# A two-block transformer kernel: the forget gate's product cut in two and moved, operand lows reordered, two weight conversions moved to GpSimd, two output blocks computed jointly

### What does this kernel compute?

```python
def second_block(x, norm1, w_in, forget_bias, rel_bias, w_branch_a, w_branch_b,
              w_out, norm2, w_up, w_down, final_norm):
    for l in range(DEPTH):
        h = rms_norm(x, norm1[l])
        proj = h @ w_in[l]
        qa, ka, va, fa, qc, kc, vc, gates = jnp.split(proj, SPLITS, axis=-1)
        log_f = jax.nn.log_sigmoid((fa + forget_bias[l]).astype(jnp.float32))
        log_f = log_f.transpose(0, 2, 1)
        o_a = from_heads(forgetting_attention(to_heads(qa, H_FOX), to_heads(ka, H_FOX),
                                              to_heads(va, H_FOX), log_f))
        o_b = from_heads(chunk_band_attention(to_heads(qc, H_CHK), to_heads(kc, H_CHK),
                                              to_heads(vc, H_CHK), rel_bias[l]))
        g_a, g_b = jnp.split(jax.nn.sigmoid(gates), N_BRANCH, axis=-1)
        merged = g_a * (o_a @ w_branch_a[l]) + g_b * (o_b @ w_branch_b[l])
        x = x + merged @ w_out[l]
        h2 = rms_norm(x, norm2[l])
        x = x + jnp.square(jax.nn.relu(h2 @ w_up[l])) @ w_down[l]
    return rms_norm(x, final_norm)
```

### What was edited?

The forget gate's product is cut into its token halves: half 0 goes between the two parts of the first early gate block, half 1 between blocks 6 and 4, 5, 7 of the first gate group. Its weights lie in a corner of `Gh` instead of a weight slot. The dense products there rotate over four PSUM banks instead of three; the first gate group begins with block 3, which gets a bank and an eviction of its own. The lows of the gate operands are made in the order in which the blocks use them, as a stream of VectorE's own, and the lows of two weights move to GpSimd. The first two blocks of the product with `w_out` run jointly: steps 0 to 5 of both, then 6 and 7 of both, each with the low operand last. The costs that the model gives to the small forget steps change, too.

```diff
+        fw = Gh[:, 0, 3, 0:128].rearrange("p (k c) -> p k c", k=8)
...
+                elif what == ("fg",):
+                    take_raw(job)
+                    CONVERTED.append(job)
...
-        JOBS2 = [((kd, 0), (0,), False) for kd in "qkv"] + [(("gate", i), (0,), False) for i in (n_plain, 0, 1)]
-        JOBS2 += [(("gate", i), (1,), True) for i in (0, 1)] + [((kd, 0), (1,), False) for kd in "qkv"]
-        JOBS2 += [(("fg",), both, False)]
-        DENSE2, early = [], [("ga", 0, 1), ("ga", 0, 2)]
-        for x, job, half in project(JOBS2):
-            DENSE2 += [(y, job, half) for y in (early if x[:2] == ("gate", n_plain) else (x,))]
-        occupy([x for x, _, _ in DENSE2 if x not in early], D3, n_dense)
+        JOBS2 = [((kd, 0), (0,), False) for kd in "qkv"] + [(("gate", n_plain), (0,), False), (("fg",), (0,), False)]
+        JOBS2 += [(("gate", i), (0,), False) for i in (0, 1)] + [(("gate", i), (1,), True) for i in (0, 1)]
+        JOBS2 += [((kd, 0), (1,), False) for kd in "qkv"] + [(("fg",), (1,), True)]
+        early = [("ga", 0, 1), ("ga", 0, 2)]
+        DENSE2 = project(JOBS2)
+        i = [x[:2] for x, _, _ in DENSE2].index(("gate", n_plain))
+        job = DENSE2.pop(i)[1]
+        DENSE2.insert(i, (early[0], job, 0))
+        DENSE2.insert([x for x, _, _ in DENSE2].index(("fg", 0)) + 1, (early[1], job, 0))
+        occupy([x for x, _, _ in DENSE2 if x not in early], D3 + ("T1",), n_dense + 1)
...
-            add_group(("ga", g), g + 1, ALL, dict.fromkeys(which, 4), UP_SLOTS, dict.fromkeys(which, ("pga", g)), 3)
-        w_next[0] = half_next[0] // 2
+            add_group(("ga", g), g + 1, ALL if g else EARLY, dict.fromkeys(which, 4), UP_SLOTS, dict.fromkeys(which, ("pga", g)), 3)
+        w_next[0] = (half_next[0] + 1) // 2
...
+            elif x[:2] == ("w2", "fg"):
+                w.wait_ge(*at("dve_residual", 0, 3))
...
+        LATE_ON_POOL = (("w2", "gate", n_plain, 0), ("w2", "gate", 0, 0))
...
-            def product(x, ks, high, low, operand_high, operand_low, ready, cost=227, out=None, begin=True, late=()):
+            def product(x, ks, high, low, operand_high, operand_low, ready, cost=227, out=None, begin=True, parts=(0, 1, 2)):
 
                 free_bank(x)
                 into = psum[bank[x]][:, :] if out is None else out
-                todo = [(n, k) for n in range(3) for k in ks if k not in late]
-                todo += [(n, k) for n in range(3) for k in late]
+                todo = [(n, k) for n in parts for k in ks]
...
-                for item in DENSE2:
+                *most, forget, turn = DENSE2
+                for item in most:
                     yield from project(*item)
-                for g in range(n_gate_groups):
+                yield from blocks(("ga", 0), (3,))
+                yield from project(*turn)
+                yield from blocks(("ga", 0), (6,))
+                yield from project(*forget)
+                yield from blocks(("ga", 0), (4, 5, 7))
+                for g in range(1, n_gate_groups):
                     yield from blocks(("ga", g))
...
-                for x, job, half in WO2:
-                    yield from whole(x, job, half, "m", late=(6, 7) if x[1:] == (0, 0) else ())
+                for ks in (range(6), (6, 7)):
+                    for x, job, half in WO2[:2]:
+                        yield from whole(x, job, half, "m", ks, 0 in ks, (0, 2, 1))
+                for x, job, half in WO2[2:]:
+                    yield from whole(x, job, half, "m")
...
+            def blocks(label, some=range(1, 8)):
 
                 for p, begin, kn, where, _ in group[label]:
                     x = label + (p,)
+                    if p not in some:
+                        continue
...
-                yield 80
+                yield Shared(200)
...
+                    if g == 0 and p in (6, 5):
+                        y = label + (3,)
+                        if p == 6:
+                            also(("clear",) + y, "dve_evac", y, "first")
+                            w.wait_ge(*at("dve_evac", x))
+                            w.wait_ge(*at("dense", *y))
+                            e.tensor_tensor(u2, psum[bank[y]][:, :], u2, ALU.add).then_inc(*raised("dve_evac", y, "first"))
+                        else:
+                            also(("clear",) + x, "dve_evac", y)
+                            w.wait_ge(*at("dve_evac", y, "first"))
+                            e.tensor_tensor(u2, b, u2, ALU.add).then_inc(*raised("dve_evac", y))
+                        yield dve(H)
...
-                    if x not in ON_POOL:
+                    if x not in ON_POOL + LATE_ON_POOL:
...
-                    for name in ("T2", "T3", "T1", "T4"):
-                        half, j = OA_PLACE[name]
-                        high, low = ga_slots[name]
+
+            def gate_operand_lows():
+                for name in ("T2", "T3", "T1", "T4"):
+                    half, j = OA_PLACE[name]
+                    high, low = ga_slots[name]
+                    for k in range(4):
                         w.wait_ge(*at("act_gsums", name, k))
                         w.wait_ge(*at("dve_gsums", "T4", k))
-                        also(("ga_lo", name, k), "dve_gsums", name, k, "low")
-                        e.tensor_tensor(low[:, k, :], x[half, j], high[:, k, :].bitcast(F32), ALU.subtract).then_inc(
-                            *raised("dve_gsums", name, k, "low"))
+                        also(("ga_lo", name, k), "dve_glows", name, k)
+                        e.tensor_tensor(low[:, k, :], xb[:, half, k + 4 * j, :], high[:, k, :].bitcast(F32), ALU.subtract
+                                        ).then_inc(*raised("dve_glows", name, k))
                         yield dve_shared(H)
...
+                for half in both:
+                    x = ("fg", half)
+                    w.wait_ge(*at("dense", *x))
+                    w.wait_ge(*at("added", "x1", 1, 7))
+                    also(("clear",) + x, "act_squares", x)
+                    e.copy(fT[half], psum[bank[x]][0:16, :]).then_inc(*raised("act_squares", x))
+                    yield act(H)
...
-                    elif kind == "fg":
-                        w.wait_ge(*at("dense", *x))
-                        w.wait_ge(*at("added", "x1", 1, 7))
-                        also(("clear",) + x, "act_evac", x)
-                        e.copy(fT[half], psum[bank[x]][0:16, :]).then_inc(*raised("act_evac", x))
-                        yield act(H)
...
-                for p in [p for p, *_ in group[label]] if g else (2, 6, 7, 5, 4, 3):
+                for p in [p for p, *_ in group[label]] if g else (2, 5, 3, 4):
...
-                for k in range(4):
-                    for name in ("T2", "T3", "T1", "T4"):
-                        half, j = OA_PLACE[name]
+                for name in ("T2", "T3", "T1", "T4"):
+                    half, j = OA_PLACE[name]
+                    for k in range(4):
                         w.wait_ge(*at("dve_gsums", name, k))
                         w.wait_ge(*at("dve_residual", 1, 7))
+                        if (name, k) == ("T1", 3):
+                            w.wait_ge(*at("dense", "fg", 1))
...
+                for x in LATE_ON_POOL:
+                    yield from weights(x)
```

More of the change, by code:

```diff
@@ L617, in two_block_kernel @@
             add_group(label, n2 + 1, ALL, dict.fromkeys(UP_SLOTS, 2), UP_SLOTS, dict.fromkeys(UP_SLOTS, ("pba", n2)), 3)
-        w_next = half_next[0] // 2
+        w_next = (half_next[0] + 1) // 2
         n_dense = 0
@@ L641, in two_block_kernel @@
         occupy([x for x, _, _ in UP0], D3, n_dense)
-        half_next[0] = 0
+        half_next[0] = w_next % 2 * 2
         raw_tenant[3] = ("n", "x2")
@@ L662, in two_block_kernel @@
             if n2 == 0:
-                w_next = half_next[0] // 2 % 2
+                w_next = (half_next[0] + 1) // 2 % 2
                 raw_next[0] = raw_next[0] % 4 % 3
@@ L934, in conversion @@
                 src = Wr[:, raw[x], 0:64].rearrange("p (k c) -> p k c", k=8)
-                dst = Wh[:, slot[x], 0:128].rearrange("p (k c) -> p k c", k=8)
-                return src, dst[:, :, 0:8], dst[:, :, 8:16], 64
+                return src, fw[:, :, 0:8], fw[:, :, 8:16], 64
             if x in FIRST:
@@ L1048, in product, with whole @@
                     yield cost * len(todo[i:i + 4])
-            def whole(x, job, half, of, ks=range(8), late=(), begin=True):
+            def whole(x, job, half, of, ks=range(8), begin=True, parts=(0, 1, 2)):
                 s = slot[job]
@@ L1059, in whole @@
                 yield from product(x, ks, lambda k: Wh[:, s, k * 128:k * 128 + 128], lambda k: Wl[:, s, k * 128:k * 128 + 128],
-                                   lambda k: high[:, half, k, :], lambda k: low[:, half, k, :], ready, late=late, begin=begin)
+                                   lambda k: high[:, half, k, :], lambda k: low[:, half, k, :], ready, begin=begin, parts=parts)
```

(23 more changed lines are left out.)

### Where does the old version spend its time?

One profiled execution on the slowest core, in us unless ns is written; L12 is line 12 of the kernel. 1 busy time (PEld: TensorE's weight loads), 2 busy tenths in 40 slices (PEclk: granted clock), 3 DMA queues, 4 the chain that ended last, 5 costly groups with the idle time before them and its releaser, 6 DMA issues.

```text
span 1813.5 us, 25135 instructions
## 1 busy us (share of the span) xinstructions
PE 1788.7 (99%) x8847; PEld 1499.9 (83%) x8847; DVE 1354.4 (75%) x2570; ACT 857.7 (47%) x1660; POOL 471.1 (26%) x432
## 2 busy tenths in 40 slices
PE   9999999999999999999999999999999999999998
PEld 7888778876888888888888877888888888888887
DVE  7698574897455877778878897697767777777777
ACT  6687133545334665556656443353223234334334
POOL 1110010002330000023222143015656645223223
PEclk9999999999999999999999999999999999999999
DMA  5101412432332221122216337434444477546333
GB/s 213 47 24 36 146 41 99 137 127 94 110 111 99 74 62 52 59 87 78 79 48 215 100 107 238 141 115 136 149 156 163 152 257 293 183 147 237 107 124 132
DMA packets 82700, 225.57 MB, mean 124 GB/s; under 512 B 8784, under 2 KB 16272, under 8 KB 79504
## 3 DMA queue, kind: packets, MB, share of 16 engines
q1 hardware_dynamic: 82160, 223.58, 36.8%
q10 hardware_dynamic: 416, 0.39, 0.1%
HBM read 161.52 MB, written 52.99 MB: 118 GB/s over the span
## 4 chain that ended last, share of the span: by engine, by line
PE 87%; DVE 8%; ACT 3%; issue 2%; POOL 0%; DMA 0%; DVEq 0%; SPq 0%; POOLq 0%; ACTq 0%
PE D L1043 54%; PE S L1043 14%; PE T L1043 6%; PE PV L1397 4%; PE T L1363 3%; PE S L1335 2%; PE S L1336 2%; PE D L1084 1%; DVE SPs L1604 1%; ACT SPs L2398 1%; DVE acc L1426 1%; DVE xe L2202 0%; DVE Wl L2104 0%; DVE C L1698 0%; PE D L1105 0%
## 5 line engine op out<-in xcount | busy, mean ns | idle before, releaser
L1043 PE MATMUL D<-Hh,Wh 128*128 128x512 f32 x1076 | 287.6, 399 | 1.8 <-ACT Wh L2672 1.2
L1043 PE MATMUL D<-Hh,Wl 128*128 128x512 f32 x1076 | 282.5, 393 | 0.0
L2672 ACT CAST Wh<-Wr 128x1024 fp32r<-128x1024 f32 (+2 forms) x187 | 151.6, 811 | 270.3 <-PE D L1043 208.4
L1043 PE MATMUL D<-Hl,Wh 128*128 128x512 f32 x1076 | 279.4, 392 | 0.0
L1043 PEld LDWEIGHTS D<-Hh,Wh 128*128 128x128 f32 x1076 | 197.8, 189 | 43.7 <-issue 3.4
L1043 PEld LDWEIGHTS D<-Hl,Wh 128*128 128x128 f32 x1076 | 199.1, 188 | 39.1
L1043 PEld LDWEIGHTS D<-Hh,Wl 128*128 128x128 f32 x1076 | 198.0, 188 | 38.1
L2104 DVE TENSOR_TENSOR Wl<-Wr,Wh 128x1024 fp32r<-128x1024 f32 (+2 forms) x181 | 185.8, 1027 | 42.8 <-ACT Wh L2672 42.2
L2672 ACT CAST Wh<-Sx 128x512 fp32r<-128x512 f32 (+1 forms) x120 | 70.5, 592 | 143.2 <-PE D L1043 74.7
L2410 ACT ACTIVATE SP<-SP,sm 128x640 f32<-128x640 f32 (+7 forms) x128 | 94.5, 738 | 64.9 <-DVE sm L1637 64.4
L2104 DVE TENSOR_TENSOR Wl<-Sx,Wh 128x512 fp32r<-128x512 f32 (+1 forms) x120 | 104.2, 878 | 23.9 <-ACT Wh L2672 23.4
(11 more groups left out here) (377 smaller groups left out, 3642.6 us busy)
## 6 DMA issues: line engine op xcount, KB each, us to landing
Wr<-w SPq DMA_DIRECT2D x62, 512.0 KB, 3.4
f_scratch<-xe SPq DMA_DIRECT2D x28, 768.0 KB, 4.9
Wr<-wdn SPq DMA_DIRECT2D x34, 512.0 KB, 4.4
Wr<-wo SPq DMA_DIRECT2D x32, 512.0 KB, 3.4
Wr<-wup SPq DMA_DIRECT2D x27, 512.0 KB, 3.9
T<-f_scratch SPq DMA_DIRECT2D x11, 1024.0 KB, 6.2
Hl<-f_scratch SPq DMA_DIRECT2D x10, 1024.0 KB, 6.4
K<-K SPq DMA_DIRECT2D x32, 256.0 KB, 3.3
```

The costliest lines, as they stand in the source:

```text
L1043: m = e.matmul(into, (low if n == 2 else high)(k), (operand_low if n == 1 else operand_high)(k), start=begin and (n, k) == todo[0], stop=( ...
L2672: e.copy(high, src).then_inc(*raised("act_weights", x))
```

### How fast was the old version?

| | |
|---|---|
| time, median of three runs | 1816.09 us (1815.35 to 1816.82) |
| profiled execution, its time | 1815.28 us |
| profiled execution, its span | 1813.5 us |
| TensorE busy (matmul) | 1788.7 us, 99% |
| VectorE busy | 1354.4 us, 75% |
| ScalarE busy | 857.7 us, 47% |
| GpSimd busy | 471.1 us, 26% |
| chain that ended last, by engine | TensorE 87%, VectorE 8%, ScalarE 3%, issue 2% |

### What happened to the run time?

New time over old: 0.9939, so faster.

The changed kernel takes 1806.01 us (median of four, 1803.20 to 1806.98) beside 1815.72 us for the kernel before; the ratio is 0.9939, 95% interval 0.9926 to 0.9951: faster by 0.6%. Timed a second time it took 1803.87 us beside 1817.48 us, ratio 0.9928 (0.9912 to 0.9944). The span of the profiled execution went from 1813.5 to 1804.4 us.

What follows compares the result with a forecast made beforehand. TensorE was taken as the limit, busy nearly all the time, so only its idle gaps and the half-clock products after them could be won. The terms 4.5 + 1.2 + 2 = 7.7 us gave 1808.4 us, range 1804.5 to 1813.0.

Steps and rivals of the forecast that it cites:

- turn from the norm to the gates: Between norm and gate products: TensorE's waits and slowed products there total 7.9 us, of which 4.5 were counted as won.
- the first place: Between 376 and 390 us: TensorE idles 2.24 us; the forget gate's first half goes there, with VectorE nearly full.
- the second place: Before 439.65 us: TensorE waits 2.56 us for VectorE's eviction of a gate block; the forget gate's second half goes there.
- the slow products: Eight products at half clock after each of two TensorE waits near the gates: 1.37 and 1.78 us more than normal.
- filler: Forget gate's product halves, run where TensorE idles around 380 us and before 439.65 us; part of the 4.5 us counted.
- the relief of VectorE: Before the gates: two weight conversions move to GpSimd and lows not needed yet go behind; part of the 4.5 us.
- the slot: Projection at 568.93 us: forget weights leaving the rotation turn its parity, so the 1.19 us wait goes; counted 1.2.
- The joint output blocks: Before the output product: eighteen second-block products run before the last two operands are needed; about 2 of 3.39 us go.
- The rival: GpSimd's two conversions come late and slow VectorE, operand waits grow, kernel takes 1818 us; chance of slower 0.07.

### Why was the prediction right?

The forecast was 1808.4 us, a gain of 7.7; measured were 1806.01 us, a gain of 9.7, and 13.6 in a second timing. The main cause is the one forecast: at the turn from the norm to the gates TensorE's waits of 2.24 us around 380 us (the first place) and 2.56 us before 439.65 us (the second place) went away, and the slow products behind them. The stretch from the first early gate product to the projections behind the gates fell from 193.9 to 185.1 us, in both profiles of the changed kernel. At the first place this took the two means that the forecast named together, the forget gate's product as filler and the relief of VectorE. With the product whole again and all else changed, the stretch took 7.7 us more and the kernel 1811.83 us, 5.8 and 8.0 above the changed kernel's two timings; with the relief undone and the filler kept, the stretch took 6.2 us more and the kernel 1807.68 us. The two costs exceed the gain of 8.8 us when added, and how it divides between the two stays open.

That the total came so close is in part luck: up to the output blocks 14.0 us were won, 6.3 more than counted, and 4.9 were lost behind them, which the sum didn't hold.

- **Turn from the norm to the gates: counted 4.5 us of 7.9 to be had; measured 7.6.** The stretch fell by 8.8 us, with the 1.2 of the slot. This is the term that was mis-sized. The forecast let part of the wait move on since VectorE was full (12.74 of 14 us). But with the relief undone VectorE was as busy there as with it (11.64 and 11.67 us), and yet TensorE waited 2.90 us at the first place for the early gate's weight low: what counted was which step stood in VectorE's queue, not how full it was. Without the filler the wait there was 3.36 us, of which some 2 us (an estimate) come from an addition on VectorE that took 2.71 us instead of 0.68 beside GpSimd's weight low.
- **Most of the second place's wait did not need the filler.** The forecast put the second half of the forget product into the 2.56 us before 439.65 us. Without the filler only 0.78 us came back. In the kernel before the eviction stood behind three steps of the forget gate's chain on VectorE that took 2.6 us beside GpSimd; in the kernel without the filler the three took 0.64 us and were over in time. Which part of the change brought this was not tried alone.
- **The slow products: counted 1.37 us at the first place and 1.78 at the second.** Where they fall is in part chance: in the kernel before with only the output blocks changed, the same waits at the first place left the granted clock at 1.00 (0.88 in the kernel before) and eight products took 2.10 us instead of 3.48, while twelve instead of eight were slow at the second place.
- **The slot: counted 1.2 us, because the forget weights leave the rotation of slots.** The wait did hang on the slot, but not for that reason: with those weights still outside and only the rounding of the slot count put back, the wait came again, 1.19 us. It is the rounding up, which the change also brought, that frees the slot. The time didn't rise (1805.18 us), since that kernel lost less in the down projection; a worth in the time isn't shown.
- **The joint output blocks: counted 2 us of 3.4; measured 3.95 in the stretch**, with these blocks alone on the kernel before as with the whole change, and 3.8 us in the time when alone (1813.69 beside 1817.48). The forecast left part of the idle time standing because VectorE must still finish and the third block's weights come later. It didn't hold: eighteen products of the second block cover what the last operands still need, and the third block's weights came in time, with no wait at either. Undone in the changed kernel they cost 4.4 us in the stretch, but the time is only 1.4 and 3.5 us above the two timings (1807.40 us), since less was lost later.
- **Not in the sum, won:** 1.4 us in the first 40 us, in code that the change doesn't touch. The kernel orders its steps by a model, and new steps and costs far behind gave the first norm another place in VectorE's queue: TensorE waited 1.74 us for the result of its first half, and the same in the kernel before with the joint blocks alone; in the changed kernel it doesn't wait there, and 0.27 us for the second half's.
- **Not in the sum, lost:** 4.9 us behind the output blocks, 4.5 in a second profile. Six profiles with the changed kernel's early order lost 2.0 to 4.9 us there, the two with the old one 0 and 0.7. That the changed early part brings the loss is argued from these eight profiles, not shown. Of the 4.9 us in the first profile 3.1 are waits of TensorE for operands, and of the 4.5 in the second 2.3; the longest, 1.71 to 1.92 us instead of 0.42 in four of the six, follows a 1 MB transfer that landed after 7.7 to 7.9 us instead of 4.7 to 5.2. Why it does, with nearly the same order of the engines behind that place, stays open: the lead of a kernel doesn't order the losses (2.0 us at a lead of 9.9, 4.4 at 6.8).
- **The rival, that GpSimd's two conversions come late and slow VectorE**, made no wait of TensorE in the changed kernel: the first was done at 371.87 us and the product that reads it ran at 375.32 without a wait. But it isn't void: without the filler VectorE's addition of 2.71 us beside the second conversion lies on the chain to TensorE's wait of 3.36 us.

The one new wait, 1.01 us at 449.05 us, came with the change. With the filler undone 0.51 us of it stayed, so it is only in part the filler's. ScalarE's timeline in the changed kernel:

```profile
442.87 1.28 ACT L2371 ACT_TABLE_LOAD   x1
...
444.44 1.28 ACT L2674 ACT_TABLE_LOAD   x1
...
448.41 0.59 ACT L2663 COPY tg<-D 128x512 f32<-128x512 f32 x1 [1.42 <-DMA gate_scratch<-tg]
```

The forget gate's logarithm now falls between two of the gates' activations, so ScalarE loads tables twice in a row, 2.56 us, and the gate's store and the bank's eviction follow late. The kernel before loads twice there as well, but 7.6 us apart (440.57 and 448.17 us), and has no such wait.

### What carries over to other kernels?

A product that nobody waits for yet can fill a place where TensorE waits for a chain on another engine: cut it to the size of each gap, and check that what stands just ahead of it in the queue doesn't wait itself (here a weight low in VectorE's queue, 2.90 us). Before a wait is filled, look at what the engine that ends it did just before: at the second place the eviction stood behind small steps that took 1.22 and 1.14 us instead of 0.23 and 0.19. Where a product's last operands come late, run the early contraction steps of two outputs first. Read a gain at landmarks along the whole trace: of 14.0 us won up to the output blocks 9.1 reached the end.

### What did the runs show of the hardware?

- A GpSimd subtraction of 128x1024 took 2.42 us where VectorE took 1.22, and 2.99 when VectorE ran an addition of two tiles of on-chip memory (0.68 us) beside it. The other way round, VectorE's addition of 0.68 us took 2.71 when such a subtraction had begun 0.20 us before it, and ended 0.55 us behind that. The Trainium skill, "SBUF — State Buffer", section "SBUF: two separate sides", says that the two engines share a pair of ports under an exclusive lock, which a VectorE instruction with two inputs in that memory takes as well; the 2.99 and the 2.71 us agree with it. The first norm's step of 128x4 on GpSimd took 1.39 us in one order of VectorE's steps and 3.13 in another that puts a weight low of 1.22 us beside it; VectorE was busy in both, so what held it longer isn't shown.
- The same 1 MB transfer, with the same issues around it, landed after 4.7 to 5.2 us in four profiles and after 7.7 to 7.9 in the four others.
- With a wait of 2.90 us at 378 us the granted clock was 0.79 between 376 and 392 us, and eight forget products took 3.49 us against 2.09 in the changed kernel; after a wait of 1.19 us eight products took 2.11, close to the 1.98 of a running stream. The same short waits can leave the clock alone or not: after 0.68, 0.94 and 0.62 us within 7 us the eight products behind took 3.48 us in one profile and 2.10 in another.
